# An encoder trunk with dilated attention, pooling and a mixture of experts: the mixer rebuilt around query tiles, with 15 weight buffers for the experts

## What was changed

Attention is computed query-major in units of 128 queries and all four heads of a group, against 128 or 256 keys; 48 units a layer. VectorE takes each row's negated maximum from PSUM, ScalarE makes the exponential with it as bias, TensorE transposes the result, VectorE copies it back, and TensorE multiplies by the values. For the groups of dilation 16 and 4 the output, denominator and maximum go to a scratch in memory and are read back per 512 tokens; the three groups are then weighted and summed. Pooling is a product with a band matrix; the pooling map is folded into its output projection. The gates use tanh in place of the sigmoid, with all gate weights loaded once. Gates, output projection, residual, the norm's statistics, the transposes for the router and its logits are one loop. h is kept in memory (h1, hp), loaded by tile, and the expert outputs are added in the next norm. Nearly all barriers are gone. Weight buffers are 15, of which 12 are requested before the loop; the row buffers for the experts are 8 in and 8 out, requested 6 blocks ahead. Weights come in a layout made on the host with contiguous rows per partition.

```diff
-NSLOT, NPRE = 9, 4
-NPROJ, NATT = 24, 32
+NSLOT = 15
+NXE, NYE, LOOK = 8, 8, 6
+DIL = (16, 4, 1)
+NSLOTS = 50
+def pp_tables():
+    first = []
+    for c in range(4):
+        first.append([("q", 0, 0, c), ("q", 0, 1, c), ("k", 0, 0, c), ("k", 0, 1, c), ("w", 2 * c), ("w", 2 * c + 1)])
...
+    for a, s0, s1 in ((1, 0, 15), (2, 16, 31)):
+        keys = [(x, a, j, c) for c in range(4) for x in ("q", "k") for j in range(2)]
+        keys += [("v", a, i) for i in range(n_vtiles(a))]
+        for s, ks in spread(keys, cost, s0, s1).items():
+            slots[s] += ks
+    for u in range(16):
+        slots[u].insert(0, ("v", 0, u))
+    keys = []
+    for c in range(4):
+        keys += [("u", t) for t in range(4 * c + (c > 0), min(16, 4 * c + 5))]
+        keys += [("p", g, c) for g in range(4)]
+    for s, ks in spread(keys, cost, 32, 49).items():
+        slots[s] += ks
...
+    def pe_score(e, l, v):
...
+        sb = S2[v % 2]
+        for h2 in range(2):
+            e.matmul(out=sb[:, h2, 0:2 * nk], lhsT=identb[:], rhs=bias_of[a][:, h2:h2 + 3:2, b0:b0 + nk], start=True, stop=False)
+        for j in range(2):
+            for h2 in range(2):
+                ps = slice(64 * h2, 64 * h2 + 64)
+                t = e.matmul(out=sb[:, h2, j * nk:(j + 1) * nk], lhsT=qT[a % 2][ps, j, qc:qc + 128],
+                             rhs=kT[a % 2][ps, j, kc:kc + nk], start=False, stop=(j == 1))
+        t.then_inc(sem("score"), 1)
+    def pe_attn(e, l):
+        for s in range(NSLOTS):
+            if s < 48:
+                pe_score(e, l, s)
+            for key in PP_FILL[s][0]:
+                pe_pp(e, l, key)
+            if 1 <= s < 49:
+                pe_ptrans(e, l, s - 1)
+            for key in PP_FILL[s][1]:
+                pe_pp(e, l, key)
+            if s >= 2:
+                pe_pv(e, l, s - 2)
+    def dve_max(e, l, v):
...
+        e.tensor_reduce(out=dst.rearrange("p (j h) -> p h j", j=2),
+                        in_=S2[v % 2][:, :, 0:2 * nk].rearrange("p h (j n) -> p h j n", j=2),
+                        axis=AX.X, op=ALU.max, negate=True).then_inc(sem("max"), 1)
+    def act_exp(e, l, v):
...
+        for h in range(4):
+            nb = obf[v % 4][:, 132 + h:133 + h] if a < 2 else ng1[:, u % 8, h:h + 1]
+            t = e.activation(out=pe_[v % 2][:, h, 0:nk], in_=S2[v % 2][:, h % 2, h // 2 * nk:(h // 2 + 1) * nk], func=AF.Exp, bias=nb)
+    def pe_merge(e, l):
+        for s in range(32):
+            pe_gate(e, l, s)
+            if s == 2:
+                pe_pp(e, l, ("o", 3))
+            if s % 2 == 1 and s >= 9:
+                pe_tile(e, l, (s - 9) // 2)
+        for t_ in range(12, 18):
+            pe_tile(e, l, t_)
+    def pe_tile(e, l, t_):
+        if 0 <= t_ - 2:
+            pe_logits(e, l, t_ - 2)
+        if t_ < NT:
+            pe_wout(e, l, t_)
+        if 0 <= t_ - 1 < NT:
+            pe_htrans(e, l, t_ - 1)
+    def pool_sum(e, n, tt):
...
+        e.tensor_tensor(out=hA[tt % 4][:], in0=hA[tt % 4][:], in1=yA[tt % 3][:, 0, :], op=ALU.add).then_inc(sem("y0add"), 1)
+    def dve_sum(e, n, tt):
+        e.wait_ge(sem("y0add"), n * NT + tt + 1)
+        e.tensor_tensor(out=hA[tt % 4][:], in0=hA[tt % 4][:], in1=yA[tt % 3][:, 1, :], op=ALU.add).then_inc(sem("hsum"), 1)
+    def pool_mixer(e, l):
...
+        projected(e, l, ("o", 3))
+        for m in range(4):
+            pool_weight(e, l, m)
+        e.wait_ge(sem("pb"), (l + 1) * 32)
+        for m in range(4, 12):
+            pool_weight(e, l, m)
     def pe_program(e):
         e.wait_ge(sem("identb"), 1)
-        e.wait_ge(sem("biasT"), 16)
         for l in range(2):
             pe_norm(e, l)
-            phase_end(e, "pe")
             pe_attn(e, l)
-            phase_end(e, "pe")
-            pe_denom(e, l)
-            phase_end(e, "pe")
-            pe_pool(e, l)
-            phase_end(e, "pe")
-            pe_gate(e, l)
-            phase_end(e, "pe")
+            pe_merge(e, l)
             pe_router(e, l)
-            phase_end(e, "pe")
             pe_experts(e, l)
             phase_end(e, "pe")
```

More of the change, by code:

```diff
@@ L42, in attn_units @@
[L42 to L64, removed]
+C_ID, C_TRI, C_ONE, C_IOTA = 0, 128, 256, 384
@@ new lines, with v_tile, n_vtiles, attn_unit @@
+C_ID2, C_P2, C_I2K = 512, 544, 545
+C_N = 609
+NSLOT = 15
+NXE, NYE, LOOK = 8, 8, 6
+DIL = (16, 4, 1)
+HGRP = (2, 1, 0)
+def v_tile(a, i):
+    if a == 0:
+        return 0, 128, i
+    sub, j = (i // 5, i % 5) if a == 1 else (0, i)
+    length = S_ // DIL[a]
+    lo, hi = max(0, 128 * j - 64), min(length, 128 * j + 64)
+    return lo, hi - lo, sub
+def n_vtiles(a):
+    return (16, 20, 17)[a]
+def attn_unit(a, u):
+    if a == 0:
+        return 128 * u, 128 * u, 128, 0, ((u, 128, 0),)
+    blk, sub = (u // 4, u % 4) if a == 1 else (u, 0)
+    length = S_ // DIL[a]
+    lo, hi = max(0, 128 * blk - 64), min(length, 128 * blk + 192)
+    per = length // 128 + 1
+    tiles = []
+    for j in (blk, blk + 1):
+        t0, rows, _ = v_tile(a, sub * per + j)
+        tiles.append((sub * per + j, rows, t0 - lo))
+    return sub * length + 128 * blk, sub * length + lo, hi - lo, lo - (128 * blk - 64), tuple(tiles)
@@ new lines, in spread @@
+def spread(keys, cost, first, last):
+    total = sum(cost(k) for k in keys)
+    out = {s: [] for s in range(first, last + 1)}
+    at = 0.0
+    for k in keys:
+        out[min(last, first + int(at / total * (last + 1 - first)))].append(k)
+        at += cost(k)
+    return out
+PP_COST = {"q": 2.1, "k": 2.1, "v": 1.05, "w": 0.3, "u": 2.1, "p": 0.6, "o": 0.9}
+NSLOTS = 50
[3 more added lines that the diff above has]
+        first.append([("q", 0, 0, c), ("q", 0, 1, c), ("k", 0, 0, c), ("k", 0, 1, c), ("w", 2 * c), ("w", 2 * c + 1)])
+    slots = {s: [] for s in range(NSLOTS)}
+    cost = lambda k: PP_COST[k[0]]
+    for a, s0, s1 in ((1, 0, 15), (2, 16, 31)):
[11 more added lines that the diff above has]
+        slots[s] += ks
+    for c in range(3):
+        slots[40 + 4 * c].append(("o", c))
+    fill = {s: (ks[:(len(ks) + 1) // 2], ks[(len(ks) + 1) // 2:]) for s, ks in slots.items()}
+    return first, fill
@@ new lines, with pp_engine @@
+PP_FIRST, PP_FILL = pp_tables()
+def pp_engine(key):
+    return {"q": "act", "k": "act" if key[1] == 0 else "dve", "v": "dve", "w": "act", "u": "act", "p": "act", "o": "dve"}[key[0]]
+PP_KEYS = [k for c in range(4) for k in PP_FIRST[c]]
+PP_KEYS += [k for s in range(NSLOTS) for part in PP_FILL[s] for k in part]
+PP_KEYS += [("o", 3)]
+NPP = len(PP_KEYS)
+PP_AT = {k: n for n, k in enumerate(PP_KEYS)}
+PP_COUNT = {"act": 0, "dve": 0}
+PP_ORD = {}
+for _k in PP_KEYS:
+    PP_COUNT[pp_engine(_k)] += 1
+    PP_ORD[_k] = PP_COUNT[pp_engine(_k)]
@@ L203, in build @@
-    Tb = [Bx[i][:].bitcast(BF16).rearrange("p (c n) -> p c n", c=8) for i in range(2)]
-    sc_banks = [B[2], B[3], Bx[0]]
-    pv_banks = [B[4], B[5], Bx[1]]
+    G_ = 65536
+    X_ = 32768
+    SA = 98304
+    SB = SA + 26880
+    W_ = SB + 26784
+    WP = W_ + 24576
+    TH = WP + 12288
+    H2 = TH + 4096
+    P_ = H2 + 4096
+    xnT = at("xnT", [128, 8, S_], BF16, X_)
+    pe_ = [at("pexp%d" % i, [128, 4, 256], BF16, 2048 * i) for i in range(2)]
+    pT = [at("pT%d" % i, [128, 4, 2, 128], BF16, 4096 + 2048 * i) for i in range(2)]
@@ L239, in w_loaded @@
     def w_loaded(l, m):
-        per = [len(range(s_, 192, NSLOT)) for s_ in range(NSLOT)]
-        return 16 * (l * per[m % NSLOT] + m // NSLOT + 1)
+        return 16 * (l * len(range(m % NSLOT, 192, NSLOT)) + m // NSLOT + 1)
     ENGINES = ("pe", "act", "dve", "pool", "sp")
@@ new lines, in pe_xn @@
+    def pe_xn(e, l, tt):
+        e.wait_ge(sem("xnb"), l * NT + tt + 1)
+        if tt >= 2:
+            e.wait_ge(sem("xnT_act" if tt % 2 == 0 else "xnT_dve"), l * 8 + tt // 2)
+        for c in range(8):
+            t = e.transpose(out=Ta[tt % 2][:, c, :], in_=xnb[tt % 2][:, c * 128:(c + 1) * 128], identity=identb[:])
+        t.then_inc(sem("xn_tp"), 1)
+    def pe_norm(e, l):
+        for tt in range(4):
+            pe_xn(e, l, tt)
+        for c in range(4):
+            for i, key in enumerate(PP_FIRST[c]):
+                pe_pp(e, l, key)
+                if i < 4 and c < 3:
+                    pe_xn(e, l, 4 * (c + 1) + i)
@@ new lines, in pe_ptrans, with pe_pv @@
+    def pe_ptrans(e, l, v):
+        a, u = v // 16, v % 16
+        _, _, _, _, tiles = attn_unit(a, u)
+        V = l * 48 + v
+        e.wait_ge(sem("exp"), V + 1)
+        if v > 0:
+            e.wait_ge(sem("pT"), V)
+        for h in range(4):
+            for kt, (_, rows, ko) in enumerate(tiles):
+                t = e.transpose(out=pTb[0:rows, h, kt, :], in_=pe_[v % 2][:, h, ko:ko + rows], identity=identb[:])
+        t.then_inc(sem("ptrans"), 1)
+    def pe_pv(e, l, v):
+        a, u = v // 16, v % 16
+        _, _, _, _, tiles = attn_unit(a, u)
+        V = l * 48 + v
+        e.wait_ge(sem("pT"), V + 1)
+        if v > 0:
+            e.wait_ge(sem("ov"), V)
```

(173 more changed lines are left out.)

1274 lines of the change are left out of this document (650 added, 624 removed).

## The program it belongs to

```python
def dilated_band_attention(q, k, v, bias_tab, dilation, n_side):   # n_side = 64 in all three groups
    # query i attends to i + dilation * j, |j| <= 64; 4 heads of 64 channels per group
    logits = einsum(q, k) * HEAD_DIM ** -0.5 + pos_bias            # masked to the band
    m = max(logits); p = exp(logits - m); den = sum(p)
    return (p / den) @ v, m + log(den)                             # o, lse

def dilated_attention_mixture(q, k, v, rel_bias):                  # groups (128,1), (512,4), (2048,16)
    ...
    w = softmax(stack(lses), axis=0)
    o = sum(w * stack(outs), axis=0)                               # 3 groups x 4 heads -> 256 channels

def multiscale_pool(u, pool_w, pool_scale):                        # 4 groups of 128 channels, windows 2, 4, 8, 16
    outs = [mean over the centred window - u]
    return einsum(outs, pool_w) * pool_scale

def hybrid_mixer(xn, ...):
    q, k, v, u, gates = split(xn @ w_in, [768, 1536, 2304, 2816])
    y_attn = dilated_attention_mixture(q, k, v, rel_bias) @ w_proj_attn
    y_pool = multiscale_pool(u, pool_w, pool_scale) @ w_proj_pool
    g = sigmoid(gates)
    return (g[0] * y_attn + g[1] * y_pool) @ w_out

for l in range(2):
    h = h + hybrid_mixer(rmsnorm(h, norm_mix_g[l]), ...)
    # top-1 of 8 groups, top-2 of its 8 experts; 64 SwiGLU experts of width 512
    h = h + hierarchical_moe(rmsnorm(h, norm_ffn_g[l]), ...)
return rmsnorm(h, norm_final_g)
```

## Baseline

| | before |
|---|---|
| median of three runs | 5123.28 us (5122.7 to 5125.93) |
| profiled execution, its own time | 5105.7 us |
| its span (slowest core) | 5104.7 us |
| TensorE busy | 2886.2 us (57%) |
| VectorE, ScalarE, GpSimd busy | 1090.7, 932.1, 1057.2 us (21%, 18%, 21%) |
| chain of waits: share of PE, DMA, issue | 43%, 32%, 8% |
| largest part of the chain | overflow weight loads, 30% |
| read from and written to device memory | 1381.29 MB, 66.58 MB |
| mean granted TensorE clock, 8 cores | 0.741 to 0.745 |

### Profiler output for the unedited kernel

One profiled execution on the slowest core, in us unless ns is written; L12 is line 12 of the kernel. 1 busy time (PEld: TensorE's weight loads), 2 busy tenths in 40 slices (PEclk: granted clock), 3 DMA queues, 4 the chain that ended last, 5 costly groups with the idle time before them and its releaser, 6 DMA issues.

```text
span 5104.7 us, 61784 instructions; the slowest of 8 cores (5075.3 to 5104.7 us)
## 1 busy us (share of the span) xinstructions
PE 2886.2 (57%) x22940; PEld 2071.7 (41%) x23208; DVE 1090.7 (21%) x1903; ACT 932.1 (18%) x1536; POOL 1057.2 (21%) x1193
## 2 busy tenths in 40 slices
PE   2666648864455555555346666686645555555551
PEld 1444313363344444444224442233534444444441
DVE  2122233324011111111322122432421111111114
ACT  2222221110111111111122212112011111111111
POOL 1000012212233323333110000121033333233330
PEclk9766579956777777777667665897577777777775
DMA  4100046624999999999510100574079999999994
GB/s 94 13 7 7 1 55 62 63 64 72 174 171 172 172 174 170 172 168 171 142 19 7 13 1 10 70 67 75 23 132 172 174 173 171 173 169 172 172 171 144
DMA packets 307198, 539.75 MB, mean 106 GB/s; under 512 B 230684, under 2 KB 232732, under 8 KB 257760
## 3 DMA queue, kind: packets, MB, share of 16 engines
q0 software_dynamic: 290000, 490.11, 60.2%
q1 hardware_dynamic: 16912, 45.67, 2.6%
HBM read 1381.29 MB, written 66.58 MB: 284 GB/s over the span
## 4 chain that ended last, share of the span: by engine, by line
PE 43%; DMA 32%; issue 8%; ACT 7%; DVE 6%; POOL 2%; ACTq 0%; POOLq 0%; SPq 0%; DVEq 0%
DMA wov<-w_gate_e,wix 30%; PE ps_B L504 12%; PE ps_B L481 4%; PE ps_B L287 4%; ACT pt L569 3%; PE ps_B L293 3%; PE ps_B L397 2%; PE ps_B L384 2%; PE ps_B L389 2%; PE ps_B L407 2%; PE ps_B L324 2%; ACT xeT L629 1%; PE ps_B L378 1%; PE ps_B L420 1%; PE ps_B L317 1%
## 5 line engine op out<-in xcount | busy, mean ns | idle before, releaser
L504 PE MATMUL ps_B<-xeT,ws 128*128 128x128 bf16 x8192 | 601.3, 247 | 466.5 <-ACT xeT L629 466.5
L504 PEld LDWEIGHTS ps_B<-xeT,ws 128*128 128x128 bf16 x8192 | 584.8, 124 | 480.4 <-issue 480.4
L504 PE MATMUL ps_B<-xeT,wov 128*128 128x128 bf16 x3968 | 355.7, 276 | 678.4 <-DMA wov<-w_gate_e,wix 678.4
L504 PEld LDWEIGHTS ps_B<-xeT,wov 128*128 128x128 bf16 x3968 | 347.8, 135 | 685.3 <-issue 685.3
L926 DVE TENSOR_TENSOR hw<-sil,ps_B 128x512 bf16<-128x512 f32 x190 | 130.7, 688 | 1789.7 <-PE ps_B L504 1789.7
L633 ACT ACTIVATE sil<-ps_B 128x512 f32<-128x512 f32 x190 | 114.2, 601 | 1225.8 <-PE ps_B L504 1225.7
L997 POOL DMA_DIRECT2D ws<-w_down_e x128 | 71.0, 555 | 1042.4 <-PE ps_B L481 1038.9
L639 ACT ACTIVATE ye<-ps_B,cws 128x512 bf16<-128x512 f32 x190 | 130.6, 687 | 794.2 <-DMA y_scr<-ye,yix 475.8
L915 DVE TENSOR_SCALAR ye<-ps_B,cws 128x512 bf16<-128x512 f32 x190 | 142.7, 751 | 497.5 <-DMA y_scr<-ye,yix 362.4
L287 PE MATMUL ps_B<-xnT,wh 128*128 128x512 bf16 x736 | 210.0, 436 | 62.2 <-DMA wh<-w_in 58.1
L1019 POOL DMA_INDIRECT xe<-xt_scr,xix x190 | 199.3, 1049 | 219.6 <-DVEq L249 162.3
(11 more groups left out here) (175 smaller groups left out, 4122.7 us busy)
## 6 DMA issues: line engine op xcount, KB each, us to landing
ws<-w_gate_e POOLq DMA_DIRECT2D x128, 1024.0 KB, 21.5
ws<-w_up_e POOLq DMA_DIRECT2D x128, 1024.0 KB, 25.8
ws<-w_down_e POOLq DMA_DIRECT2D x128, 1024.0 KB, 26.0
wgt<-w_in POOLq DMA_DIRECT2D x128, 256.0 KB, 5.3
yt<-y_scr SPq DMA_DIRECT2D x32, 512.0 KB, 4.3
wh<-w_in POOLq DMA_DIRECT2D x36, 256.0 KB, 6.1
h<-x SPq DMA_DIRECT2D x16, 512.0 KB, 19.4
xt_scr<-xnT SPq DMA_DIRECT2D x32, 256.0 KB, 2.0
```

The source lines that it names most:

```text
L504: t = e.matmul(out=bank(n)[:, fc * 128:(fc + 1) * 128], lhsT=w[:, c, fc, :], rhs=xeT[k][:, c, :], start=(c == 0), stop=(c == 7))
```

## Expected

Taken as bound by TensorE and barrier waits outside the expert loop, by DMA engines inside it. Mixers 735 and 755 us, two expert loops of 1216 and an end of 95 sum to 4017, so 4015 us, range 3870 to 4210.

## On the chip

Faster: a run takes 15.2% less time than it did.

| | before | after |
|---|---|---|
| median | 5121.82 us (10 runs, 5112.08 to 5183.35) | 4338.57 us (10 runs, 4329.58 to 4382.44) |
| ratio | | 0.8478 (95% interval 0.8457 to 0.8499): 15% faster |
| profiled execution: span | 5104.7 us | 4330.1 us |
| TensorE, VectorE, ScalarE, GpSimd busy | 2886.2, 1090.7, 932.1, 1057.2 us | 2496.3, 1084.1, 894.2, 914.8 us |
| granted TensorE clock over the cores | 0.741 to 0.745 | 0.796 to 0.811 |

What follows compares the result with a forecast made beforehand.

Steps and rivals of the forecast that it cites:

- Attention at 290 us a layer: Attention per layer: counted matmul groups plus scores and transposes, estimated 330 us at the low clock, 240 at the full one; took 290.
- the risk that a unit's round trip stays bare: Attention: four-head units not hidden by projections take about 18 us instead of 6, adding 1150 us over 96 units; slower: 0.02.
- Merged loop (gates, output projection and the router's token pass) at 285 us: Merged loop per layer: 960 matmuls at 0.24 us, 230 us, plus router transposes and logits: 285 us.
- Rest of the router at 95 us: Routing tail after the merged loop, per layer: stays near 95 us.
- Norm stages, with projections in their gaps, at 65 and 85 us: Norm ahead of attention, with projections in its gaps: 65 us, in the second layer 85 us.
- End (last sum, norm and store) at 95 us: Final combine, norm and store: 80 us before, now bound by loads and stores, about 95 us with its first waits.
- Expert loop at 1216 us: Expert loop per layer: 8 fewer weights to move at 6.1 us each give back 49 of some 1265 us: 1216 us.

## Looking back

### Why the prediction was right in direction and wrong in size

The main cause of the 783 us is that the changed attention keeps TensorE supplied: projections and pooling products stand between the scores, the transposes and the value products of a unit. Attention, denominators and pooling fell from 637 us to 279 in the first layer and from 625 to 280 in the second. With the same instructions issued in another order, each unit's steps one straight after another, attention took 538 and 533 us and the kernel 4848 us: 517 us, two thirds of the gain, are gone. The idle time of TensorE in that stage of the first layer went from 44 to 208 us, and its busy time from 235 to 330 us at a clock of 0.71 in place of 0.91. The rest of the gain is work and stages that went: about 99 us (637 less 538) and 92 us (625 less 533) in these stages, and 78 and 77 us where gates, output projection and the router's token pass became one loop. Against it stand the norm of each layer and the end, together some 148 us longer than before. The removed barriers are worth about 26 us by the medians with them put back (4364 against 4339), which the interval does not separate from nothing.

It is shown that this order is needed for the gain. How much of it the larger units alone give is not: the kernel before also had projections between its units, though each of its 192 one-head units still waited for its exponential, 171 us in the first layer, and no run kept those units in the new order.

Point by point:

- Attention at 290 us a layer, by counting matmuls at two clocks: 279 and 280. The reason why a slower kernel was unlikely was right; the risk that a unit's round trip stays bare was real, but sized too high at 18 us for a unit: bare, a unit took 11 us (538 over 48). That 290 came so near is partly luck. The step priced the 53 groups of eight matmuls that project the values as 512 columns wide, 0.285 us each; they are at most 256 wide and took 0.127 us each (53.8 us over 424). It counted the first q and k groups too, which run in the norm stage, and it had no idle time. TensorE was busy 235 us and idle 44. The step also had TensorE wait for the accumulation before; the waits of the value product in that trace end at the exponential alone (341 us over both layers).
- Merged loop (gates, output projection and the router's token pass) at 285 us: 323 and 325. The step summed TensorE's work, which was busy 270 us, and left out what else uses the DMA engines. Eight weights of 1 MB are requested when the gate products end, and the tail of the loop, which loads and stores token tiles, stands behind them: two stores of 256 KB took 20 and 26 us, the tail 84 us. With the weights requested after the tail, the last logits came 25 and 32 us earlier and the kernel took 4311 us, 28 us less.
- Rest of the router at 95 us: 67 in both layers. The term was read too long already for the kernel before, where this part took 74 us; 56 us of error the other way.
- Norm stages, with projections in their gaps, at 65 and 85 us, the largest miss: 132 and 186, 168 us too low together. The step took the stage for its engines' work. In the first layer the first token tile landed at 40 us, while weights moved beside it (DMA share 0.96 from 0 to 44 us), and then groups of four tiles took 22 to 23 us each, TensorE waiting for the normalised tile. In the second, GpSimd waited 108 us for expert outputs. The trace shows these waits; no run changed these two stages, so their cause is read and not tested.
- End (last sum, norm and store) at 95 us: 161. The step named loads and stores as the bound. What bounds it is the round trip of a tile through four and three buffers, at a DMA share of 0.45. With sixteen buffers it took 90 us, near the 95 that was meant for a stage without that wait. By the Trainium skill, page "Perfetto Trace Analysis", section "Roofline", low use of both matmuls and memory points to dependencies as the limit; the trace agrees, with no matmul in the stage and 157 GB/s, where 280 were had with more buffers.
- Expert loop at 1216 us, from 49 us of transfers moved ahead of a loop of 1265: 1255. The loop before was 1282 and 1279 us, so some 15 us of the miss stood in the starting figure. The transfers did end sooner: 1201 us after the loop began, against some 1261 before (1217 to 2478). But the step stopped at the last transfer. TensorE ran behind by the stock in the buffers and worked on for 53 us, where it had been some 22 us with nine buffers. With twelve buffers the work after the last transfer was 36 us and the loop 18 us shorter. With a second set of overflow buffers besides, requested one overflow block earlier, weights landed 71 us after their request in place of 28 and the stock was gone: what kept TensorE behind was its wait for each overflow load. The loop was no shorter for it, as the transfers ended some 25 us later, with a DMA share of about half for the last 30 us or so; why is open.

The misses add up: norms 168, end 66, merged loops 78, expert loops 77, less 56 for the router and 21 for attention, is 312 us; 4017 us forecast and 312 are 4329, and the profiled span is 4330.1.

### What to carry to other kernels

Put independent matmuls between the dependent steps of a chain, and look at the granted clock as well as at idle time: bare, attention had 164 us more idle time and 95 us more busy time, most of that at the lower clock. Price a stage that streams tiles by the round trip through its buffers, not by bytes or busy time, and ask what a prefetch delays that stands behind it in the DMA engines. A loop bound by transfers ends with the work on whatever its buffers hold; buffers that are not filled ahead of the loop made this longer here (53 us with fifteen, 36 with twelve) and brought no transfer forward.

### What the runs showed of the hardware that was not expected

A VectorE operation of 128 x 128 floats that takes 0.16 us took 12.82 us, from 711.5 to 724.3 us, while GpSimd cleared buffers up to 724.2 us; this was in the kernel that requested eight expert weights later, which also moved the clearing. The Trainium skill, page "SBUF — State Buffer", section "SBUF: two separate sides", says that VectorE and GpSimd share a port pair under an exclusive lock, for VectorE in a two-port mode or with two inputs in SBUF against a GpSimd operation that reads it, and that the loser waits for the whole instruction. The trace agrees that the loser waits, though no row tells the mode of the held operation; here it waited across the last two or three of eight memsets (by their even spacing) and all of three more, not for one instruction. The trace also agrees that not every VectorE operation is held: reductions, two-input operations and a reciprocal on the same small tiles, from 709.5 to 711.5 us, took their usual 0.25 to 0.29 us while the memsets ran.

With the same matmuls in attention, TensorE was granted a clock of 0.91 on the mean (between its levels of 1.2 and 2.4 GHz, 0.5 and 1.0) when it was busy 235 of 279 us in the order of the changed kernel, and 0.71 when each unit's steps were issued one straight after another and it was busy 330 of 538 us.
